# Norm squares added in pairs on VectorE, head sums in wider products, the first block of x earlier, half of adaLN moved into gate/up

**Profiler page.** The page is one execution under the profiler, slowest core; times in us unless marked ns, Lnnn a source line. Parts: engine busy times, 40 slices in busy tenths (PEclk is TensorE's granted clock), DMA queues, the critical chain, the costliest instruction groups (busy, mean ns, idle before and its releaser), DMA issues.

```text
span 2703.3 us, 57927 instructions; the slowest of 8 cores (2674.8 to 2703.3 us)
## 1 busy us (share of the span) xinstructions
PE 2255.2 (83%) x24096; PEld 1442.3 (53%) x24096; DVE 1457.1 (54%) x2866; ACT 1179.9 (44%) x2503; POOL 484.5 (18%) x912
## 2 busy tenths in 40 slices
PE   0667877877887699979988888888888699999998
PEld 0445666666665344534444667666666444544443
DVE  3288797788697332212223788778877632212222
ACT  1256576566565221212212567667766522212311
POOL 0311211211211122221132111111111022221200
PEclk9778999989998899989999899999999799999999
DMA  7984553543444666882387332443244466896511
GB/s 204 199 223 130 171 174 118 179 151 129 160 147 122 178 164 138 214 236 74 80 206 197 122 119 73 140 146 126 79 134 123 121 123 130 169 219 208 182 65 63
DMA packets 175284, 401.19 MB, mean 148 GB/s; under 512 B 18608, under 2 KB 79664, under 8 KB 175024
## 3 DMA queue, kind: packets, MB, share of 16 engines
q0 software_dynamic: 84960, 235.46, 34.4%
q1 hardware_dynamic: 88912, 157.83, 18.6%
q10 hardware_dynamic: 1152, 4.19, 0.4%
HBM read 355.47 MB, written 94.90 MB: 167 GB/s over the span
## 4 chain that ended last, share of the span: by engine, by line
PE 61%; DVE 15%; DMA 13%; ACT 7%; issue 3%; POOL 1%; SPq 0%; DVEq 0%; POOLq 0%; ACTq 0%
PE PS L69 61%; DVE BIG L84 7%; DMA wbf<-w_in_bf 4%; ACT BIG L72 4%; DVE BIG L90 3%; DMA w_in_bf<-wbf 3%; ACT BIG L75 2%; DMA BIG<-ada_w 2%; DVE BIG L93 1%; DMA XN<-xend 1%; DVE XN L84 1%; DMA XN<-h 1%; DMA wbf<-wd 1%; DVE XO L90 1%; DVE BIG L81 1%
## 5 line engine op out<-in xcount | busy, mean ns | idle before, releaser
L69 PE MATMUL PS<-BIG,wbf 128*128 128x512 bf16 x3168 | 706.0, 382 | 29.0 <-DVE BIG L84 15.3
L84 DVE TENSOR_TENSOR BIG<-BIG,PS 128x384 bf16<-128x384 bf16 (+2 forms) x400 | 242.7, 622 | 594.4 <-PE PS L69 482.4
L69 PE MATMUL PS<-BIG 64*64 64x64 bf16 (+3 forms) x12256 | 403.0, 201 | 153.5 <-DVE BIG L84 83.2
L69 PEld LDWEIGHTS PS<-BIG,wbf 128*128 128x128 bf16 x3168 | 307.6, 98 | 397.9 <-issue 24.2
L69 PE MATMUL PS<-HBF,wbf 128*128 128x256 bf16 x3456 | 444.1, 284 | 74.8 <-DMA wbf<-w_in_bf 39.0
L69 PEld LDWEIGHTS PS<-BIG 64*64 64x64 bf16 (+1 forms) x12256 | 287.5, 109 | 337.1 <-issue 150.3
L69 PEld LDWEIGHTS PS<-HBF,wbf 128*128 128x128 bf16 x3456 | 333.4, 101 | 155.0 <-DMA wbf<-w_in_bf 46.5
L2001 POOL DMA_DIRECT2D wbf<-w_in_bf x378 | 203.6, 539 | 1117.5 <-PE PS L69 1045.0
L72 ACT ACTIVATE BIG<-PS 128x512 f32<-128x512 f32 (+1 forms) x304 | 163.5, 558 | 526.7 <-PE PS L69 526.6
L84 DVE TENSOR_TENSOR BIG<-BIG 128x192 f32<-128x192 f32 (+4 forms) x560 | 298.6, 566 | 20.9 <-ACT BIG L72 3.7
L75 ACT CAST BIG<-PS 128x384 bf16<-128x384 f32 (+2 forms) x448 | 184.8, 443 | 184.9 <-PE PS L69 183.3
(11 more groups left out here) (87 smaller groups left out, 2109.5 us busy)
## 6 DMA issues: line engine op xcount, KB each, us to landing
wbf<-w_in_bf POOLq DMA_DIRECT2D x378, 256.0 KB, 3.9
BIG<-ada_w SPq DMA_DIRECT2D x88, 512.0 KB, 4.8
xmid<-XO SPq DMA_DIRECT2D x16, 1024.0 KB, 9.5
wbf<-w_in POOLq DMA_DIRECT2D x54, 256.0 KB, 6.3
w_in_bf<-wbf POOLq DMA_DIRECT2D x54, 256.0 KB, 6.2
XN<-xend SPq DMA_DIRECT2D x12, 1024.0 KB, 7.1
wbf<-wg POOLq DMA_DIRECT2D x44, 256.0 KB, 4.7
wbf<-wu POOLq DMA_DIRECT2D x44, 256.0 KB, 5.8
```

Source lines behind the costliest of these rows:

```text
L69: return self.go(self.e.matmul(*a, **k))
L84: return self.go(self.e.tensor_tensor(*a))
```

**Old kernel.**

- time, median of 3 runs (lowest to highest): 2706.03 us (2705.98 to 2706.91)
- the profiled execution's own time: 2704.97 us
- its span on the slowest core (fastest core): 2703.3 us (2674.8 us)
- busy, TensorE / VectorE / ScalarE / GpSimd: 2255.2 / 1457.1 / 1179.9 / 484.5 us
- share of the chain that ended last, TensorE / VectorE / DMA / ScalarE: 61% / 15% / 13% / 7%
- mean granted TensorE clock, of full speed: 0.943

**Task.**

```python
def rmsnorm(x, gain, eps=1e-6):
    return x * rsqrt(mean(x * x, -1) + eps) * gain

cs = silu(c)
for l in range(2):
    mod = cs @ ada_w[l] + ada_b[l]                 # 6 x 1024 numbers
    sh1, sc1, g1, sh2, sc2, g2 = split(mod, 6)
    p = (rmsnorm(x, norm1_g[l]) * (1 + sc1) + sh1) @ w_in[l]
    y = concat(rglru(p_a), hgrn2(p_b), rwkv7(p_c)) * beta   # head norms, kk / |kk|, mean and variance over each head of 64
    x = x + g1 * (y @ w_out[l])
    h = rmsnorm(x, norm2_g[l]) * (1 + sc2) + sh2
    x = x + g2 * ((silu(h @ w_gate[l]) * (h @ w_up[l])) @ w_down[l])
return rmsnorm(x, final_g)
```

**Patch.**

- Every norm: VectorE adds the second square buffer into the first (128x512 f32), and TensorE multiplies only the sum by ones: four products of 256 columns in place of eight for a block, one of 512 in place of two for the last half. ScalarE writes the next two squares only after TensorE has read the sum.
- Sums over heads: two products (512 and 256 columns) in place of three of 256, and one of 512 in place of two of 256.
- The first block's x is loaded after the sixth row of `ada_w` in place of after the sixteenth, its norm is woven into the last of these rows, and the constants `CST` are loaded later instead.
- adaLN of layer 1: 5, 5, 5, 5 and 4 rows in the blocks 3 to 7 in place of 8 each; the other 24 rows move from there and from DRAIN1 (8 rows) to the second gate/up of layer 0.

```diff
 STEP1, STEP2 = places(PHASE1), places(PHASE2)
+FIRST = {"norm": (0.55, 0.95)}
 DRAIN1 = {"scan": (0.0, 0.97)}
 DRAIN2 = {"out": (0.0, 0.36), "n2": (0.0, 0.3), "n2b": (0.38, 0.75)}
...
 ADA0 = [(0, j) for j in range(16)]
 ADA_ALL = [(l, j) for l in range(L) for j in range(48)]
-ADA_STEP = [ADA_ALL[a:b] for a, b in ((16, 28), (28, 40), (40, 48), (48, 56), (56, 64), (64, 72), (72, 80), (80, 88))]
-ADA_FFN = ADA_ALL[88:]
+ADA_STEP = [ADA_ALL[a:b] for a, b in ((16, 28), (28, 40), (40, 48), (48, 53), (53, 58), (58, 63), (63, 68), (68, 72))]
+ADA_FFN = ADA_ALL[72:]
+
+AMF_AT = [1 + i * 8 // 5 for i in range(len(ADA_FFN))]
 def emit(nc, at, known):
@@ -497,6 +500,11 @@
         return f_dve.of("a", q, 2 * NM - 1)
+    def pe_heads(pe, bk, src):
+
+        pe.matmul(pb(bk), bones, flat(src)[:, 0:512], start=True, stop=True)
+        return pe.matmul(pb(bk + 1, TB), bones, flat(src)[:, 512:768], start=True, stop=True)
+
     def pe_norm(pe, s):
         if s and s % NTB == 0:
...
             bk = 0
         yield
         for half in range(2):
-            for i in range(2 * half, 2 * half + 2):
-                pe.wait_ge(*n_act.of("sq", s, i))
-                if i == 0:
-                    if s % NTB:
-                        pe.wait_ge(*b_act.of("v12", s - 1))
-                    elif s:
-                        pe.wait_ge(*n_act.of("ln2", s - 1))
-                        pe.wait_ge(*o_dve.of(s - 1, 7))
-                    else:
-                        pe.wait_ge(*consts.of("pool"))
-                for j in range(2):
-                    last = pe.matmul(pb(bk, TB), ONES[:], NSQ[i % 2][:, j, :], start=i == j == 0, stop=i == 3 and j == 1)
-                last.then_inc(*n_pe.up(s, i))
+            if half == 0:
+                if s % NTB:
+                    pe.wait_ge(*b_act.of("v12", s - 1))
+                elif s:
+                    pe.wait_ge(*n_act.of("ln2", s - 1))
+                    pe.wait_ge(*o_dve.of(s - 1, 7))
+                else:
+                    pe.wait_ge(*consts.of("pool"))
+            pe.wait_ge(*n_dve.of("pair", s, half))
+            for j in range(2):
+                last = pe.matmul(pb(bk, TB), ONES[:], NSQ[0][:, j, :], start=half == j == 0, stop=half == j == 1)
+            last.then_inc(*n_pe.up(s, half))
             yield
             yield
         for _ in range(6):
...
             if t == 15:
                 pe.wait_ge(*c_act.of("a", s))
                 pe.wait_ge(*c_dve.of("rk", s))
-                for hp in range(3):
-                    last = pe.matmul(pb(2, TB, hp * TB), bones, EB[:, hp, :], start=True, stop=True)
+                last = pe_heads(pe, 2, EB)
                 last.then_inc(*c_pe.up("bon", s))
             for i, ch in enumerate(CI_PROJ.get(t, ())):
                 pe_project(pe, s, ch, pb(3 if t in (1, 4, 7, 10) else 2, TB, i * TB))
...
             yield
         pe.wait_ge(*a_act.of("sq", s))
         pe.wait_ge(*c_act.of("kln", s))
-        for cc in range(2):
-            last = pe.matmul(pb(4, TB, cc * TB), bones, U[:, cc, :], start=True, stop=True)
-        last.then_inc(*a_pe.up("ss", s))
+        pe.matmul(pb(4), bones, flat(U), start=True, stop=True).then_inc(*a_pe.up("ss", s))
         yield
         yield
         yield
...
     def pe_dl(pe, q):
         def squares(v):
-            pe.wait_ge(*z_act.of("sq", v))
-            if v == 0:
+            if v == 1:
                 pe.wait_ge(*gu_done(q))
-            pe.matmul(pb(v // 8), ONES[:], NSQF[v % 2], start=v % 8 == 0, stop=v % 8 == 7).then_inc(*z_pe.up("t", v))
+            pe.wait_ge(*z_dve.of("pair", "t", v))
+            pe.matmul(pb(v // 8), ONES[:], NSQF[0], start=v % 8 == 1, stop=v % 8 == 7).then_inc(*z_pe.up("t", v))
         for v in range(18):
             h, f = v // 8, v % 8
             if v < 16:
...
         act.activation(NSQ[1][:], XN[:, 2:4, :], AF.Square).then_inc(*n_act.up("sq", s, 1))
         yield
         yield
+        act.wait_ge(*n_pe.of(s, 0))
         for i in (2, 3):
-            act.wait_ge(*n_pe.of(s, i - 2))
             act.activation(NSQ[i % 2][:], XN[:, 2 * i:2 * i + 2, :], AF.Square).then_inc(*n_act.up("sq", s, i))
         yield
         yield
-        act.wait_ge(*n_pe.of(s, 3))
+        act.wait_ge(*n_pe.of(s, 1))
         act.activation(RSTD[:], pb(bk, TB), AF.Ln, bias=eps6, scale=1.0 / D).then_inc(*n_act.up("ln", s))
         act.wait_ge(*n_act.of("ln", s))
         act.activation(RSTD[:], RSTD[:], AF.Exp, scale=-0.5).then_inc(*n_act.up("rstd", s))
...
     def act_amf(act):
         for v in range(TICKS["amf"]):
-            if v % 2 == 0 and 4 <= v < 4 + 2 * len(ADA_FFN):
-                i = (v - 4) // 2
+            if v in AMF_AT:
+                i = AMF_AT.index(v)
                 if i < 2:
-                    act.wait_ge(*c_dve.of("ah", NTB - 1))
-                    act.wait_ge(*c_act.of("vb", NTB - 1))
+                    act.wait_ge(*st_xb[2 + i].of(0, 6 + i))
                 else:
                     act.wait_ge(*ada_dve.of(*ADA_FFN[i - 2]))
                 act.dma_start(out=AFSLOT[i % 2], in_=ada_d[ADA_FFN[i]]).then_inc(*ld_adaf[i % 2].up(*ADA_FFN[i]))
...
                 else:
                     weave(STEP2, a2=act_a2(act, s), b2=act_b2(act, s), cp=act_cp(act, s), out=act_out(act, s - 1), n2=act_n2(act, s - 2))
             s = s0 + NTB - 1
-            if l < L - 1:
-                weave(DRAIN1, scan=act_scan(act, s), gu=act_gu(act, q0), amf=act_amf(act))
-            else:
-                weave(DRAIN1, scan=act_scan(act, s), gu=act_gu(act, q0))
+            weave(DRAIN1, scan=act_scan(act, s), gu=act_gu(act, q0))
             weave(DRAIN2, d=act_d(act, q0), out=act_out(act, s), n2=act_n2(act, s - 1), n2b=act_n2(act, s))
             if l < L - 1:
-                weave(gu=act_gu(act, q0 + 1), norm=act_norm(act, s + 1))
+                weave(gu=act_gu(act, q0 + 1), norm=act_norm(act, s + 1), amf=act_amf(act))
             else:
                 weave(LAST, gu=act_gu(act, q0 + 1), fin=act_fin(act))
...
         dve.wait_ge(*ada_act.of("c"))
         for n, (l, j) in enumerate(ADA0):
             dve_ada(dve, l, j, ASLOT[n % 3], ld_ada[n % 3].of(l, j))
-        dve_ada_done(dve, 0, 0, 16)
-        dve_ada_scale(dve, 0, 0, 16, 8)
+            if n == len(ADA0) - 1:
+                dve_ada_done(dve, 0, 0, 16)
+                dve_ada_scale(dve, 0, 0, 16, 8)
+            yield
     def dve_am(dve, s):
         for _ in range(4):
             yield
         for i in range(12):
-            if i < len(ADA_STEP[s]):
-                l, j = ADA_STEP[s][i]
+            n = len(ADA_STEP[s])
+            if i * n // 12 < (i + 1) * n // 12:
+                l, j = ADA_STEP[s][i * n // 12]
                 n = ADA_ALL.index((l, j))
                 dve_ada(dve, l, j, ASLOT[n % 3], ld_ada[n % 3].of(l, j))
                 if (l, j) == (0, 27):
...
                     dve_ada_scale(dve, 0, 1, 40, 32)
                 if (l, j) == (0, 47):
                     dve_ada_done(dve, 0, 40, 48)
+                if (l, j) == (1, 23):
+                    dve_ada_done(dve, 1, 0, 24)
+                    dve_ada_scale(dve, 1, 0, 24, 8)
             yield
             yield
     def dve_amf(dve):
         for v in range(TICKS["amf"]):
-            if v % 2 and 7 <= v < 7 + 2 * len(ADA_FFN):
-                i = (v - 7) // 2
+            if v - 2 in AMF_AT:
+                i = AMF_AT.index(v - 2)
                 dve_ada(dve, *ADA_FFN[i], AFSLOT[i % 2], ld_adaf[i % 2].of(*ADA_FFN[i]))
             if v == 41:
-                dve_ada_done(dve, 1, 0, 48)
-                dve_ada_scale(dve, 1, 0, 48, 8)
+                dve_ada_done(dve, 1, 24, 48)
                 dve_ada_scale(dve, 1, 1, 48, 32)
             yield
     def dve_norm(dve, s):
-        for _ in range(5):
+        yield
+        for half in range(2):
+            dve.wait_ge(*n_act.of("sq", s, 2 * half + 1))
+            dve.tensor_tensor(flat(NSQ[0]), flat(NSQ[0]), flat(NSQ[1]), ALU.add).then_inc(*n_dve.up("pair", s, half))
+            yield
             yield
         dve.wait_ge(*n_act.of("rstd", s))
         for i in range(2):
@@ -1535,7 +1532,11 @@
     def dve_n2(dve, s):
         xo = XO[s % 2]
-        for _ in range(5):
+        yield
+        for half in range(2):
+            dve.wait_ge(*n_act.of("sq2", s, 2 * half + 1))
+            dve.tensor_tensor(flat(NSQ[0]), flat(NSQ[0]), flat(NSQ[1]), ALU.add).then_inc(*n_dve.up("ffn pair", s, half))
+            yield
             yield
         dve.wait_ge(*n_act.of("rstd2", s))
...
             h, f = v // 8, v % 8
+            if v >= 2 and v % 2:
+                dve.wait_ge(*z_act.of("sq", v - 2))
+                dve.tensor_tensor(NSQF[0], NSQF[0], NSQF[1], ALU.add).then_inc(*z_dve.up("pair", "t", v - 2))
...
                 else:
                     weave(STEP2, a2=dve_a2(dve, s), b2=dve_b2(dve, s), cp=dve_cp(dve, s), out=dve_out(dve, s - 1), n2=dve_n2(dve, s - 2), **dve_background(dve, s))
             s = s0 + NTB - 1
```

(81 more changed lines are left out.)

**After the run.** The kernel now needs 1.5% more time.

The changed kernel is slower: 2748.41 and 2749.14 us against 2705.98 to 2713.87 us, a ratio of 1.015 (95% interval 1.012 to 1.018).

A forecast was written before the change was run, and what follows sets the result against it. No engine bounds the whole span: adaLN rows and x at the start, VectorE in layer 0's STEP2, TensorE in feed-forward and end. Gains 13 + 8 + 20 + 6 - 3 = 44 us give 2662 us, range 2636 to 2692.

The forecast's parts named there:

- In the blocks I count 6 us won over all: Blocks of layer 1: VectorE gets 2.4 us more, TensorE 4.6 us less per block; 6 us won, wider products included.
- The instructions for the products of squares, priced at 0.29 us each: Sums of squares: one instruction costs TensorE 175.7/608 = 0.29 us, half of them go; counted 20 us.
- The named way to the other side: Each sum passes ScalarE, VectorE, TensorE, ScalarE; saturated VectorE lengthens blocks 4 to 5 us, giving 2724 us; slower: chance 0.08.
- The pair sum's price: Blocks: a pair sum costs VectorE half of a 1.22 us 128x1024 pass, 0.61 us; four per block, 2.4 us.
- The start: Kernel start: x and its norm pass under the adaLN rows, 16.7 us off the chain; counted as 13 us.
- The drain's wait: DRAIN1: the 7.83 us wait for a row of adaLN goes, counted as 8 us won.
- The final norm: Nine norms beside gate, up and down win 21 us, the last half some 7; counted 20 us over all.
- The 24 adaLN rows: Second gate/up: 24 moved rows, 29 us of VectorE in its slack, cost 3 us by stalls.

**Why the prediction was wrong.**

**The main cause.** Adding the squares in pairs inside the norms of the blocks cost 81 us of the mean span (76 us averaged over all executions). With only that undone and the rest of the change kept, the kernel took 2646 to 2672 us, a ratio of 0.971 to the kernel before, where the whole change gives 1.015. In six of the eight blocks of layer 1, which grew from 543.6 to 578.7 us (mean of the cores), the loss has three steps, each a run with one thing more than the last:

- The coarser hand-over: with the pair sums undone these blocks took 543.9 us; with eight products as before, but two squares handed over at a time between ScalarE and TensorE, 553.3 us, so 9.4 us.
- Half of the products in the same hand-over, without VectorE: 556.3 us, so 3.0 us. That is within the spread of the cores, and no gain.
- VectorE's sum, the largest: with VectorE adding and TensorE waiting for it, the whole change, 578.7 us, so 22.4 us. Most of it is VectorE's own part: with VectorE waiting for the squares and adding at those places while nobody waited for a sum, these blocks took 562.3 us against 543.9 without the adds, so 18.4 us (with 20 adds where the change has 22). Around the norms VectorE had no room.

The other 4 us of the last step, if the parts add up, go with TensorE waiting for VectorE's sum; that wait was not run alone. The list of waits of these blocks shows it, before and after (who waited for whom: us in total, times, longest):

```profile
PE PS L69 <- ACT NSQ L72: 1.3, 1, 1.3
```

```profile
PE PS L69 <- DVE NSQ L84: 30.5, 18, 2.1
...
DVE NSQ L84 <- ACT NSQ L72: 8.7, 6, 1.6
...
ACT NSQ L72 <- PE PS L69: 18.8, 11, 2.7
```

TensorE waited 1.3 us for squares in six blocks before and 30.5 us for sums after; VectorE now waits 8.7 us for squares, and ScalarE 18.8 us for TensorE, where it had waited 2.3.

**Point by point.**

*"In the blocks I count 6 us won over all": this step failed.* It set 2.4 us more of VectorE against 4.6 us less of TensorE in a block of layer 1 and took the difference as a small gain. VectorE's saturation had been read only in layer 0. In layer 1 the windows of the kernel before have TensorE busy 9.69 and VectorE 9.82 of 10 us: work taken from one gave nothing while the other got more. Nor did TensorE get less to do by the clock: in six blocks the products of squares kept it busy 36.2 us in place of 47.6 with the pair sums undone, but all its other instructions, the same number, 436.2 in place of 422.2 (means of the cores), as its granted clock was lower (0.91 against 0.96). The 4.6 us a block that the prediction took off TensorE came out as 0.4 us more. With the pair sums six blocks of layer 0 took 597.6 us and without them 568.1, so 4.9 us a block there; in layer 1 5.8 us.

*The instructions for the products of squares, priced at 0.29 us each, were not 0.29 us of time.* That is a mean over places with different slack. Making each product twice while the pair sums stayed lengthened six blocks of layer 1 by 13.8 us, but halving them while two squares were handed over at a time shortened nothing (556.3 against 553.3 us).

*The named way to the other side is what happened.* The prediction held that a chain of waits from ScalarE through VectorE and TensorE back to ScalarE might make each block 4 to 5 us longer and gave it 2724 us and a chance of 0.08. It was 5 to 6 us a block, and the chance was far too low, for the profile had shown VectorE busy 11.93 of 12 us on that path.

*The pair sum's price was low.* Half of a 1024-wide pass gave 0.61 us; the trace has 0.684 us (median of 80 sums), so two of them take 1.37 us where one pass of double width takes 1.22: a part of an instruction did not halve with its width. The Trainium skill, "VectorE: DVE Perf Modes", section "The TRN2 errata — SBUF-src ops pay a fixed extra latency per instruction", gives (N+151)/0.96 ns for an f32 add of two tensors, 691 ns for 512; the trace agrees to 1%.

*The start came out, but only without the pair sums.* The prediction took x and its norm off the chain and counted 13 us. With the pair sums out of the blocks' norms the first of the long runs of scan products began 11.6 us earlier; with them, 4.3 us. The first norm's sums then sit between two adaLN rows on the chain, 9 us from 42.40 to 51.39 us.

*The drain's wait was placed wrongly, and its 8 us are not shown to be the wait's.* The 7.83 us wait for a row of `ada_w` at 836.66 us is not in the drain: eight passes over rows follow it up to 871 us, those of the last block of layer 0, and the drain's eight begin at 934 us, after the feed-forward input landed at 897.54 us. The wait is gone from the chain after the change, and the rest of that last block became 7.0 us shorter without the pair sums and 3.5 us with them. But the block also lost four rows, 4.9 us of VectorE by 1.22 us each, so coming near 8 us is in part luck.

*The final norm was mis-sized.* The prediction put nine norms beside gate, up and down and the last half together at 20 us. The last half did win: 81.5 to 76.8 us from its first square to its last product. But the stretch before it, from the arrival of the feed-forward input to that first square, grew from 452.1 to 457.4 us. In the second gate/up, which lies at its end with the first half of the final norm under it, the chain shows why (start, us, what):

```profile
2489.80 0.69 DVE BIG L84
2490.49 0.61 DVE NSQ L84
2491.10 0.04 issue
2491.15 8.05 PE PS L69 x36
```

VectorE reaches the add only behind its gate/up work, and TensorE stands at the sum. On the slowest core it waited 14.4 us for sums there, where it had not waited for squares before. From one such norm to the next it is 39.70 us where it was 37.99 (core 2 of each), so a norm cost 1.7 us in place of bringing 2.3. VectorE was busy only 50.6 of 192 us there: here it is the stop in TensorE's list that costs, and not a full VectorE. The feed-forward part of layer 1 thus came out 1.6 us longer, not up to 21 us shorter (six of the nine norms at 2.3 us and the last half at 7 us).

*The 24 adaLN rows* in the second gate/up of layer 0 were counted as 3 us. The stretch around it, the whole feed-forward part of layer 0 and the first block of layer 1, grew by 2.6 us, but shrank by 1.9 us with the pair sums undone, so the price of the rows is not shown apart. Their removal from the blocks paid better than counted: without the pair sums six blocks of layer 0 fell by 32 us, of which the 12 rows taken out of them explain 14.6 (12 times 1.22 us). The other 17 us are open; the rows left are also spread wider, and that was not tried alone.

**The clock.** In six blocks of layer 1 the mean granted clock fell from about 0.965 to 0.91. In the window where the first norm waits it was 0.65, a mean over stretches at the two levels, 1.2 and 2.4 GHz, with TensorE busy 6.28 of 12 us. Four instructions took 2.07 us there against 1.13 at full clock, a factor near that between the levels. The clock fell step by step with the runs above: 0.95 with the coarser hand-over, 0.93 with half of the products in it, 0.91 with VectorE's sum. So it makes each stop dearer, and fewer products have a share in it, but it is not the cause by itself: giving TensorE its products back behind the same wait raised the clock to 0.93 and lengthened the six blocks by 13.8 us. The Trainium skill, "TensorE: Matmul & The Clock Gate", Part 1, says that the throttled clock is the default and activity releases it; the trace agrees, with 0.65 in the window where TensorE stood and 0.98 in the second gate/up of layer 1, where it was busy 174.9 of 192 us.

**What to carry to other kernels.**

Before work goes from one engine to another, read both engines' busy time in the stage where it lands, in every stage that runs it: around the norms of layer 1 TensorE, VectorE and ScalarE were all busy above 9 tenths, and work given to one of them lengthened the stage by at least as much. A stop added to a relay between in-order engines made all three wait here (30.5, 8.7 and 18.8 us in six blocks), it cost 1.7 us a norm even where VectorE had room, and coarser hand-overs cost with no work added (9.4 us in six blocks). A change of several parts is worth splitting: here one part that cost 81 us hid a gain of 50 us by the others.

**What was not expected of the hardware.**

Half of TensorE's products of squares were worth nothing on the way to the end: with half of them and no wait for VectorE, six blocks took 556.3 us at a mean granted clock of 0.93, against 553.3 us and 0.95 with all of them in the same step (one profiled execution each, and within the spread of the cores, so the 3 us are no more than a hint; that nothing was won is plain). What halving saved TensorE on the squares, 18.4 us of busy time (49.1 to 30.7), its other instructions gave back in part at the lower clock, 7.1 us (425.0 to 432.1). With VectorE's sum in front the clock was 0.91, and they gave back more than was saved: 14.0 us against 11.4.
